# The second attention of a two-layer trunk: queries of tile 1 rotated by GpSimd, and the first tile's queries put ahead of the other keys

**Profile.** How to read it: one execution, slowest core, us unless ns; L and a number is a source line. 1 busy time by engine, 2 the same in 40 slices (tenths; PEclk the granted TensorE clock), 3 DMA queues, 4 the chain that set the end, 5 groups by cost and what they waited for, 6 DMA issues and landing times.

```text
span 1231.4 us, 21710 instructions
## 1 busy us (share of the span) xinstructions
PE 1202.1 (98%) x9398; PEld 595.1 (48%) x9398; DVE 526.0 (43%) x1081; ACT 338.7 (28%) x676; POOL 54.1 (4%) x68
## 2 busy tenths in 40 slices
PE   9989999999989999999999999999999999999997
PEld 7768888888778623333433333334333333333332
DVE  6976666555776411331331142143142133313323
ACT  7575554544876200110220020012010011101101
POOL 3400000000420000000000000000000000000000
PEclk9999999999999999999999999999999999999999
DMA  9513455453616899999999999999999999999995
GB/s 369 191 38 139 172 195 181 176 194 124 259 47 241 375 397 389 413 371 429 426 428 427 427 428 427 428 425 387 430 426 427 428 427 427 427 424 428 428 427 229
DMA packets 40278, 413.54 MB, mean 336 GB/s; under 512 B 4848, under 2 KB 5360, under 8 KB 9840
## 3 DMA queue, kind: packets, MB, share of 16 engines
q1 hardware_dynamic: 39888, 412.00, 81.6%
q10 hardware_dynamic: 288, 0.09, 0.0%
HBM read 411.02 MB, written 1.05 MB: 335 GB/s over the span
## 4 chain that ended last, share of the span: by engine, by line
PE 87%; DVE 4%; DMA 3%; ACT 3%; issue 1%; POOL 1%; SPq 0%; DVEq 0%; ACTq 0%; POOLq 0%
PE PS L2620 40%; PE PS L2630 19%; PE PS L2080 7%; PE PS L2082 7%; PE PS L2081 7%; DMA arena<-in_expert_tiles 3%; PE PS L2493 2%; PE PS L2197 1%; ACT arena L921 1%; PE PS L2152 1%; PE PS L2525 1%; DMA ring<-in_dense_tiles 1%; PE PS L2101 1%; DVE w_split L1346 1%; DVE arena L1437 0%
## 5 line engine op out<-in xcount | busy, mean ns | idle before, releaser
L2620 PE MATMUL PS<-homes,arena 128*32 128x512 f32 x3192 | 351.6, 593 | 2.9 <-DVE arena L1974 1.7
L2620 PEld LDWEIGHTS PS<-homes,arena 128*32 128x32 f32 x3192 | 103.1, 110 | 240.8 <-issue 232.7
L1967 DVE SCALAR_TENSOR_TENSOR arena<-arena,PS 64x256 f32<-64x256 f32 x126 | 52.1, 414 | 377.0 <-ACT arena L1282 375.0
L2630 PE MATMUL PS<-homes,arena 128*32 128x512 f32 x1896 | 208.8, 592 | 0.0
L1282 ACT ACTIVATE arena<-PS 64x512 f32<-64x512 f32 x63 | 37.2, 590 | 460.5 <-PE PS L2620 460.5
L2080 PE MATMUL PS<-w_split,hT_hi 128*128 128x512 f32 (+2 forms) x372 | 142.3, 382 | 4.1 <-DVE w_split L1346 1.9
L2081 PE MATMUL PS<-w_split,hT_hi 128*128 128x512 f32 (+2 forms) x372 | 139.6, 375 | 0.0
L2082 PE MATMUL PS<-w_split,hT_lo 128*128 128x512 f32 (+2 forms) x372 | 139.5, 375 | 0.0
L2630 PEld LDWEIGHTS PS<-homes,arena 128*32 128x32 f32 x1896 | 61.3, 110 | 139.9 <-issue 139.3
L2620 PE MATMUL PS<-arena 128*32 128x512 f32 x936 | 103.8, 592 | 0.0
L1348 DVE SCALAR_TENSOR_TENSOR w_split<-ring,gains,w_split 128x512 fp32r<-128x512 f32 (+3 forms) x116 | 77.7, 730 | 18.4 <-ACT w_split L863 18.3
(11 more groups left out here) (235 smaller groups left out, 1029.7 us busy)
## 6 DMA issues: line engine op xcount, KB each, us to landing
homes<-in_expert_tiles SPq DMA_DIRECT2D x109, 2048.0 KB, 20.4
ring<-in_dense_tiles SPq DMA_DIRECT2D x49, 1024.0 KB, 4.8
free_homes<-in_expert_tiles SPq DMA_DIRECT2D x17, 2048.0 KB, 21.2
arena<-in_expert_tiles SPq DMA_DIRECT2D x16, 2048.0 KB, 20.1
homes<-in_expert_tiles SPq DMA_DIRECT2D x24, 1024.0 KB, 18.9
arena<-in_expert_tiles SPq DMA_DIRECT2D x18, 1024.0 KB, 22.1
x_res<-in_expert_tiles SPq DMA_DIRECT2D x4, 1024.0 KB, 13.7
ring<-in_dense_tiles SPq DMA_DIRECT2D x6, 512.0 KB, 5.8
```

The lines of the kernel that those rows point to most:

```text
L1967: ins = v.scalar_tensor_tensor(out=act_exp[64 * j:64 * (j + 1), g, :], in0=gate[0:64, g, c], scalar=1.0, in1=PS[0:64, gu_banks[k][g], c], ...
L2620: ins = pe.matmul(PS[GROUP * q:GROUP * (q + 1), gu_banks[k][g], :], xT[:, cc, o + g * GROUP:o + (g + 1) * GROUP], quarter(k_home, q), star ...
L2630: ins = pe.matmul(PS[GROUP * q:GROUP * (q + 1), 3 + g, :], tokens_T(k, c, q // 2, g), quarter(k_home, q), start=k == 0 and c == 0, stop=end)
```

**Timings so far.**

| | before |
|---|---|
| median of 3 runs | 1231.43 us (1231.17 to 1231.75) |
| the profiled execution's own time | 1233.23 us |
| its span | 1231.4 us |
| mean granted clock of TensorE | 0.996 |
| busy: PE / DVE / ACT / POOL | 1202.1 / 526.0 / 338.7 / 54.1 us |
| second attention, steps 0 to 7 (from the timeline) | about 346 to 390 us |
| experts | 425 us to the end |
| PE busy in 425 to 800 us | 373.26 of 375 us |
| DMA share in 425 to 800 us, in 800 to 1231 us | 1.00, 0.97 |

**Computes.**

```python
def mla_mixer(h, w_in, q_lora_norm, kv_lora_norm, w_uq, w_ukv, q_norm, k_norm, w_out, cos, sin):
    B, S, _ = h.shape
    z = h @ w_in
    c_q, c_kv, k_rope = jnp.split(z, (C_Q_RANK, C_Q_RANK + C_KV_RANK), axis=-1)
    c_q = rms_norm(c_q, q_lora_norm)
    c_kv = rms_norm(c_kv, kv_lora_norm)
    q = (c_q @ w_uq).reshape(B, S, C_HEADS, C_QK)
    kv = (c_kv @ w_ukv).reshape(B, S, C_HEADS, C_NOPE + C_V)
    k_nope, v = jnp.split(kv, (C_NOPE,), axis=-1)
    k_r = jnp.broadcast_to(k_rope[:, :, None, :], (B, S, C_HEADS, C_ROPE))
    k = jnp.concatenate([k_nope, k_r], axis=-1)
    q = rms_norm(q, q_norm)
    k = rms_norm(k, k_norm)
    q = jnp.concatenate([q[..., :C_NOPE], apply_rope(q[..., C_NOPE:], cos, sin)], axis=-1)
    k = jnp.concatenate([k[..., :C_NOPE], apply_rope(k[..., C_NOPE:], cos, sin)], axis=-1)
    out = dense_chunk_causal_attention(q, k, v, C_QK ** -0.5)
    return out.reshape(B, S, C_OUT) @ w_out
```

**Patch.** Queries of tile 0 are transposed before the keys of tile 1, and the scores of steps 0 and 1 follow at once. DVE rotates the queries of tile 0 around their sum of squares. The queries of tile 1 are rotated by GpSimd, and transposed in two halves of two groups of heads. Steps 0 to 3 have four buffers of probabilities in place of two, and their sums come from the exponentials' accumulator on ACT, not from a reduction on DVE. The matmuls that only keep PE busy (`FILL`) are removed for steps 0 to 3. `HI_AHEAD` moves the high splits from the steps 0, 3, 4, 5 to 3, 4, 5, 6; `LO_AHEAD` is as before. The core of the diff:

```diff
@@ -210,13 +210,13 @@
 STREAM = IN0 + OUT0 + FFN + IN1 + UKV + UQ + OUT1
 FILL_LATE = {"AB": 3, "C": 0}
-FILL = {"AB": (9, 3, 3, 3, 7), "C": (3, 3, 3, 3, 1)}
+FILL = {"AB": (9, 3, 3, 3, 7), "C": (0, 0, 0, 0, 1)}
 SCAT_BANKS = (3, 4, 5, 7)
 ADD_BANKS = (3, 4, 5, 7)
 LAST_BANKS = (0, 1, 2, 6)
-LAST_QUERY_BANKS = (0, 1, 6, 7)
+HEAD_BANKS = {(0, 0): (0, 1, 2, 3), (0, 1): (4, 5, 6, 7), (1, 0): (2, 3, 4, 5), (1, 1): (0, 1, 6, 7)}
 SLAB = 1152
-HI_AHEAD = {"AB": {}, "C": {0: (0, 0), 3: (0, 1), 4: (1, 0), 5: (1, 1)}}
+HI_AHEAD = {"AB": {}, "C": {3: (0, 0), 4: (0, 1), 5: (1, 0), 6: (1, 1)}}
 LO_AHEAD = {"AB": {2: (0, 0), 3: (0, 1)}, "C": {4: (0, 0), 5: (0, 1)}}
 LO_LATE = {"AB": ((1, 0), (1, 1)), "C": ((1, 0), (1, 1))}
 U0 = len(STREAM)
...
@@ -493,8 +493,8 @@
         def probs_of(kind, i):
             if kind == "C" and i < 4:
-                o = 512 * (i % 2)
-                return arena3[:, o:o + 512].rearrange("p (s m n) -> p s m n", s=2, m=2)
+                part = (arena3[:, 0:512], arena3[:, 512:1024], hflat[:, 1024:1536], rope_tmp)[i]
+                return part.rearrange("p (s m n) -> p s m n", s=2, m=2)
             return probs[:, i % 2, :, :, 0:P * (i // 4 + 1)]
         probsT = tabs[:, 0:1024].rearrange("p (b m n) -> p b m n", b=2, m=4)
...
@@ -827,8 +828,20 @@
                 link(pool.tensor_tensor(out, out, tmp, ALU.add))
                 pool.tensor_scalar(k_rope[:, t, 64:65], k_rope[:, t, 64:65], C_QK * EPS, None, ALU.add)\
                     .then_inc(key_rotated, 1)
-            for r in range(R_KQ1, R_NORM3):
+            for r in range(R_KQ1, R_KQ1 + NT + 1):
                 rsqrt(r)
+            zt = q1[1].rearrange("p (s n) -> p s n", n=C_QK)
+            tmp = rope_tmp.rearrange("p (s n) -> p s n", n=C_ROPE)
+            cos, sin = tab1[0][:, 1, 0:C_ROPE], tab1[0][:, 1, C_ROPE:]
+            pool.wait_ge(q_evac, 6)
+            pool.wait_ge(qk_normed, 6)
+            link(pool.tensor_tensor(tmp[:, :, 0:half], zt[:, :, C_NOPE + half:], bc(sin[:, 0:half], 1, C_HEADS), ALU.mult))
+            link(pool.tensor_tensor(tmp[:, :, half:], zt[:, :, C_NOPE:C_NOPE + half], bc(sin[:, half:], 1, C_HEADS),
+                                    ALU.mult))
+            pool.wait_ge(q_squared, 2)
+            link(pool.tensor_tensor(zt[:, :, C_NOPE:], zt[:, :, C_NOPE:], bc(cos, 1, C_HEADS), ALU.mult))
+            pool.tensor_tensor(zt[:, :, C_NOPE:], zt[:, :, C_NOPE:], tmp, ALU.add).then_inc(last_rotated, 1)
+            rsqrt(R_KQ1 + NT + 1)
             pool.wait_ge(merged, 8)
             pool.engine_nop().then_inc(scatT_ready, 1)
...
@@ -906,11 +919,14 @@
                     t, j = i // 4, i % 4
                     nk = P * (t + 1)
                     a.wait_ge(bias_ready, s0 // 2 + i + 1)
-                    if i >= 2:
-                        before = 4 if kind == "C" and i == 4 else i - 1
-                        a.wait_ge(probs_transposed, s0 + 2 * before)
-                        if kind == "C":
-                            a.wait_ge(probs_summed, before)
+                    if kind == "C" and i == 3:
+                        a.wait_ge(last_rotated, 1)
+                    elif kind == "C" and i == 5:
+                        a.wait_ge(qk_transposed, 24)
+                    elif i >= 2 and not (kind == "C" and i == 2):
+                        a.wait_ge(probs_transposed, s0 + (4 if kind == "C" and i == 4 else 2 * i - 2))
+                        if kind == "C" and i > 5:
+                            a.wait_ge(probs_summed, i - 5)
                     sm = small[kind][:, i % (2 if kind == "AB" else 4), :]
                     for s in range(2):
                         if kind == "AB" and j >= 2 and s == 1:
...
@@ -942,16 +958,29 @@
                                                ACT.Square, accum_out=stat[:, c:c + 1])
                         ins.then_inc(squared, 1)
+                def copies(j):
+                    copy_probs(2 * j)
+                    copy_probs(2 * j + 1)
+
+                def first_steps():
+
+                    transposed_heads(1, 0, range(2))
+                    copies(0)
+                    transposed_heads(1, 1, range(1))
+                    exps(2)
+                    copies(1)
+                    exps(3)
+                    exps(4)
+                    copies(2)
+                    transposed_heads(1, 1, range(2, 3))
+
                 exps(0)
                 exps(1)
-                for j in range(8):
-                    copy_probs(2 * j)
-                    copy_probs(2 * j + 1)
-                    if kind == "C" and j == 2:
-                        last_heads()
-                    elif j + 2 < 8:
-                        if kind == "C" and j == 3:
-                            exps(4)
+                if kind == "C":
+                    first_steps()
+                for j in range(3 if kind == "C" else 0, 8):
+                    copies(j)
+                    if j + 2 < 8:
                         exps(j + 2)
                     if j in HI_AHEAD[kind]:
                         i, k = HI_AHEAD[kind][j]
...
@@ -1163,25 +1192,18 @@
-
-            def last_heads():
-                transposed_heads(1, 1, range(3))
             last_values()
             query_copies(0)
             query_squares(0)
             query_copies(1)
             transposed_heads(0, 0, range(3))
+            transposed_heads(0, 1, range(3))
             query_squares(1)
-            transposed_heads(1, 0, range(3))
-            transposed_heads(0, 1, range(2))
-
-            a.wait_ge(ms_ready, R_KQ1 + 2 * NT)
-            transposed_heads(0, 1, range(2, 4))
             attention(16, "C", [first(UQ) + i for i in range(len(UQ))], X_MERGE1)
             for i in range(len(OUT1) - 2):
...
@@ -1448,9 +1472,10 @@
                     fields = sm.rearrange("p (f m s) -> p f m s", m=2, s=2)
                     v.wait_ge(exp_done, s0 + 2 * i + 2)
                     if kind == "C":
-                        v.tensor_reduce(fields[:, 2], probs_of(kind, i).rearrange("p s m n -> p m s n"),
-                                        AX.X, ALU.add).then_inc(probs_summed, 1)
-                        v.wait_ge(probs_summed, i + 1)
+                        if t == 1:
+                            v.tensor_reduce(fields[:, 2], probs_of(kind, i).rearrange("p s m n -> p m s n"),
+                                            AX.X, ALU.add).then_inc(probs_summed, 1)
+                            v.wait_ge(probs_summed, i - 3)
                         link(v.reciprocal(rinv[:, t, 4 * j:4 * j + 4].rearrange("p (s m) -> p m s", s=2), fields[:, 2]))
                     elif j >= 2:
                         link(v.tensor_tensor(fields[:, 2], fields[:, 2], fields[:, 4], ALU.add))
...
@@ -1499,20 +1524,25 @@
                 def first_steps():
-                    for i in range(3):
-                        front(i)
+                    front(0)
+                    transposed_heads(0, 1, 3)
+                    front(1)
+                    query_sums(1)
+                    transposed_heads(1, 0, 2)
+                    transposed_heads(1, 0, 3)
+                    front(2)
                     back(0)
                     front(3)
-                    query_heads(1)
+                    transposed_heads(1, 1, 1)
                     back(1)
+                    query_scales(1)
+                    front(4)
+                    final(0, 0)
                     back(2)
-                    final(0, 0)
-                    transposed_heads(1, 1)
-                    query_scales(1)
+                    transposed_heads(1, 1, 3)
                     back(3)
-                    front(4)
+                    front(5)
                     final(0, 1)
-                    front(5)
                 if kind == "C":
                     first_steps()
...
@@ -1802,12 +1833,9 @@
                 if t == 0:
                     split_ahead(first(UKV))
             key_heads(0)
-            query_sums(0)
+            query_heads(0, lambda: query_sums(0))
+            transposed_heads(0, 0, 3)
             key_heads(1)
-            transposed_heads(0, 0)
-            query_heads(0)
-            query_sums(1)
-            transposed_heads(1, 0)
             query_scales(0)
             attention(16, "C", [first(UQ) + i for i in range(len(UQ))], X_MERGE1)
...
@@ -2198,22 +2232,46 @@
                                             start=b == 0, stop=b == t)
                     ins.then_inc(pv_done, 1)
+                def step(i):
+                    transposes(2 * i)
+                    transposes(2 * i + 1)
+
+                def outputs(i):
+                    values(2 * i)
+                    values(2 * i + 1)
+
+                def first_steps():
+
+                    heads(1, 0)
+                    scores(2)
+                    scores(3)
+                    step(0)
+                    pe.wait_ge(exp_done, s0 + 4)
+                    pe.wait_ge(last_rotated, 1)
+                    heads(1, 1, range(2))
```

(100 more changed lines are left out.)

**Forecast.** In the second attention no engine is full; a chain between PE, DVE and ACT sets the pace. 2.3 us lost less 1.1 won is 1.2 slower, 1232.6, forecast slightly less at 1232.3 us, range 1228.6 to 1235.8.

**Outcome.** Run time went up by 0.51%.

| | before | changed |
|---|---|---|
| median | 1231.59 us (1230.04 to 1233.11, 6 runs) | 1237.43 us (1236.0 to 1240.79, 6 runs) |
| ratio, 95% interval | | 1.0051 (1.0034 to 1.0069) |
| profiled execution: its time, span | 1233.23, 1231.4 us | 1236.39, 1234.6 us |
| mean granted clock in it | 0.996 | 0.994 |
| busy PE / DVE / ACT / POOL | 1202.1 / 526.0 / 338.7 / 54.1 us | 1200.4 / 524.0 / 338.9 / 57.7 us |

The account below looks back on a forecast made before the run.

Parts of the forecast that it names:

- Queries of tile 0 ready earlier, and so the first step's maximum 3.4 us earlier: Start of the second attention: queries ready near 342.7 us instead of 345.9, first maximum near 345.6 instead of 348.99.
- The low splits wait for high splits that come later, and two rounds cost 2.3 us more: Exponentials of steps 5 to 7: DVE waits for high splits, rounds of 5.9 us, two taking 11.8 us against 9.5.
- Most of the early win is spent before step 5, where the last heads' transposes wait: Steps 0 to 4: added DVE work and transposes queued behind step 2's values use up most of the 3.4 us.
- Step 5 about 1.1 us earlier than before: Second attention: exponentials of step 5 start at about 368.7 us, against 369.80 before, 1.1 us won.
- A loss in the attention reaches the end nearly whole, since TensorE has no gaps in the experts: From second attention to kernel end: a microsecond won or lost arrives nearly whole, as PE is busy throughout the experts.
- "Such lists rarely overlap as badly as counted": Whole forecast: reason for going slightly below the summed 1232.6 us, to 1232.3 us.

**Why the prediction was wrong.**

Forecast were 1232.3 us, 1228.6 to 1235.8, most likely within 0.2%; measured were 1237.43 us, ratio 1.0051 (1.0034 to 1.0069). The main cause of the loss has two parts of about equal size: the high splits of weights now come one round of exponentials later, so that the low splits on DVE wait for them, and TensorE's clock falls to half between steps 4 and 5. With the high splits moved back one step and 12 filling matmuls put into TensorE's idle stretch there, the changed kernel is level with the kernel before (1.0008, interval 0.9995 to 1.0021); with the splits moved back alone it stays at 1.0022, with the stretch filled alone at 1.0023. The first part was forecast, the second was not. Steps are told below by the start of their exponentials, counted from the norm of the first tile's keys.

- **Queries of tile 0 ready earlier, and so the first step's maximum 3.4 us earlier: right.** It came 3.0 us earlier.
- **The low splits wait for high splits that come later, and two rounds cost 2.3 us more: right.** Exponentials of step 5 to those of step 7 took 12.03 us where before they took 9.47, 2.56 more. Moving the high splits late in the kernel before, and nothing else, gave the same 12.01 us and a ratio of 1.0026.
- **Most of the early win is spent before step 5, where the last heads' transposes wait: right in the place, too mild in the size.** Step 4 came 7.1 us earlier, then 11.48 us passed to step 5 where before it were 2.56, so all of the win was spent and more. The second half of those transposes stands behind the values of step 2, which need copies that stand behind the exponentials of step 4. In the kernel with the splits moved back and the stretch filled, putting those copies ahead of those exponentials (with the first high split behind them and 3 filling matmuls in place of 12) took that distance from 9.16 to 6.67 us and the kernel from 1.0008 to 0.9980 of before: the order of ACT's list held back 2.5 us of the win.
- **Step 5 about 1.1 us earlier than before: the step that failed.** It came 1.8 us later. The prediction gives this start without a sum and has no term for TensorE's clock, although the diff removes the matmuls that only keep TensorE busy, and although the wait that it names there leaves TensorE idle, for 2.93 us as measured. The clock fell to 0.50 from about 360 to 367 us; values, transposes of heads and scores took 1.97, 1.91 and 2.59 us where at full clock, in the changed kernel with 12 matmuls put into that stretch, they took 1.10, 1.04 and 1.97. With that gap filled step 5 came 1.86 us earlier, level with the kernel before. The error is 2.9 us in all; the remaining 1 us is win that was forecast and did not come. Some of it is a shorter low stretch around 353 us in the execution with the 12 matmuls, where step 4 came 0.46 us later than in the changed kernel; no run shows what the rest is.
- **A loss in the attention reaches the end nearly whole, since TensorE has no gaps in the experts: right.** 4.37 us at step 7 were 4.38 at the first gather of the experts and 4.5 at the end of the span.
- **"Such lists rarely overlap as badly as counted", by which the forecast was set below its own sum: wrong.** The count, 1.2 us slower, was already too mild: at step 7 the changed kernel was 4.37 us behind.

The profiled execution accounts for 4.5 us. The medians differ by 5.84: six executions of the changed kernel took 1236.0 to 1240.79 us, and the two longest have a granted clock of 0.986 and 0.987 where the other four have 0.993 to 0.994. They fit with more time at the low clock: 0.007 less over 1238 us is some 17 us more at half clock, an estimate from the mean clocks, where the stretch between steps 4 and 5 lasted 7. No trace was taken of them, so that part stays open. Also open is how the low clock of the changed kernel divides between the filling matmuls that it drops (their removal alone, in the kernel before, cost 0.17%) and the 2.93 us of idle time that its order makes: no run puts the dropped matmuls back into the new order.

GpSimd's rotation cost nothing that shows. It ended at 348.4 us and the transposes that need it began at 351.7. Its operations on 512 elements took 1.27 us where DVE took 0.69, a ratio of 1.8. The Trainium skill ("GPSIMD Engine Reference", 3.1 Elementwise) gives about 2 for a two-input operation, at 2048 elements; the trace comes near it.

**What to carry to other kernels.**

When work is reordered between engines, follow each pair that must keep its order (here the high and the low half of a split) through both engines' lists: moved on one side alone, the pair put waits of 1.07 and 1.67 us into the two rounds here. Matmuls that compute nothing are a part of the schedule: before they are removed, look at what the granted clock does without them, and price the work after each new idle stretch at either clock. A win at one step is worth what is left of it at the next point where the engines meet, so read the same mark at several steps.

**What was not expected of the hardware.**

In the kernel before without its twelve filling matmuls the clock fell with no idle stretch longer than 1.23 us in the 25 us ahead of it, where TensorE was busy for only 0.82 of 2 us, and it stayed down for some 10 us in which TensorE was busy for 1.56 to 2.00 of each 2 us. The same order of work kept the full clock around 353 us in one trace and lost it in another: the changed kernel showed 1.00 from 350 to 354 us, and with matmuls added only later 0.74. An exponential whose sum is taken by ACT costs a second instruction, an accumulator read of 0.20 us, and each exponential of 128 columns then took about 0.44 us from start to start (346.41 to 346.84 us, for one); the reduction on DVE that it replaces took 0.68 or 0.69 us for four.
